# Modulation by feature tile from raw fp32 weights in four column groups, merged with the first projection

**Profile.** The page is one execution under the profiler, slowest core; times in us unless marked ns, Lnnn a source line. Parts: engine busy times, 40 slices in busy tenths (PEclk is TensorE's granted clock), DMA queues, the critical chain, the costliest instruction groups (busy, mean ns, idle before and its releaser), DMA issues.

```text
span 2889.5 us, 50557 instructions
## 1 busy us (share of the span) xinstructions
PE 2801.2 (97%) x15840; PEld 2427.4 (84%) x15840; DVE 1752.6 (61%) x3315; ACT 1385.8 (48%) x2600; POOL 614.4 (21%) x518
## 2 busy tenths in 40 slices
PE   7999999999998999998999999999999999999997
PEld 6987868887688989988999988888887888888886
DVE  6655455233575466767888755555556766666666
ACT  5432255223555455455444455555555555555553
POOL 0200000010000000000001878777712111111110
PEclk9999999999999999999999999999999999999998
DMA  9755534365255454455455677777767666666674
GB/s 341 276 166 177 189 116 135 105 250 201 98 197 180 158 190 161 165 181 191 166 176 176 175 188 191 189 190 189 191 203 262 216 216 220 213 220 217 212 245 143
DMA packets 184800, 554.39 MB, mean 192 GB/s; under 512 B 54000, under 2 KB 54048, under 8 KB 180624
## 3 DMA queue, kind: packets, MB, share of 16 engines
q1 hardware_dynamic: 132480, 481.37, 50.5%
q0 software_dynamic: 51664, 67.79, 9.5%
q10 hardware_dynamic: 576, 4.19, 0.4%
HBM read 532.17 MB, written 21.10 MB: 191 GB/s over the span
## 4 chain that ended last, share of the span: by engine, by line
PE 52%; DVE 1%; ACT 0%; issue 0%; ACTq 0%; DVEq 0%
PE PS L2158 12%; PE PS L162 11%; PE PS L163 11%; PE PS L164 11%; PE PS L2160 6%; PE PS L2129 0%; DVE hb L2497 0%; DVE w_lo L153 0%; DVE stats L2472 0%; DVE hb L2469 0%; DVE hb L2495 0%; PE PS L256 0%; DVE wj_lo L2217 0%; ACT L2250 0%; ACT w_hi L146 0%
## 5 line engine op out<-in xcount | busy, mean ns | idle before, releaser
L153 DVE TENSOR_TENSOR w_lo<-raw,w_hi 128x512 fp32r<-128x512 f32 x1690 | 1170.7, 714 | 775.9 <-ACT w_hi L146 769.2
L146 ACT ACTIVATE w_hi<-raw 128x512 fp32r<-128x512 f32 x1690 | 1025.3, 629 | 847.8 <-PE PS L164 794.3
L2158 PE MATMUL PS<-h,w_hi 128*128 128x512 f32 x1504 | 523.1, 392 | 2.0 <-DVE w_lo L153 2.0
L2071 POOL DMA_INDIRECT g_dram<-gt,spot x256 | 410.9, 1605 | 353.7 <-DVE gt L2420 237.4
L2160 PE MATMUL PS<-h,w_lo 128*128 128x256 f32 x1504 | 421.8, 280 | 0.0
L162 PE MATMUL PS<-w_hi,wj_hi 128*128 128x512 f32 x1024 | 400.0, 391 | 3.8 <-DVE wj_lo L2217 3.8
L163 PE MATMUL PS<-w_lo,wj_hi 128*128 128x512 f32 x1024 | 399.5, 390 | 0.0
L164 PE MATMUL PS<-w_hi,wj_lo 128*128 128x512 f32 x1024 | 399.4, 390 | 0.0
L2158 PEld LDWEIGHTS PS<-h,w_hi 128*128 128x128 f32 x1504 | 282.0, 187 | 64.3 <-DVE w_lo L153 2.4
L2160 PEld LDWEIGHTS PS<-h,w_lo 128*128 128x128 f32 x1504 | 285.1, 190 | 0.0
L162 PE MATMUL PS<-h,w_hi 128*128 128x256 f32 x800 | 228.3, 285 | 6.5 <-DVE w_lo L153 2.9
(11 more groups left out here) (366 smaller groups left out, 4354.2 us busy)
## 6 DMA issues: line engine op xcount, KB each, us to landing
raw<-in_u_s SPq DMA_DIRECT2D x256, 512.0 KB, 4.3
raw<-in_v SPq DMA_DIRECT2D x256, 512.0 KB, 5.2
raw<-in_w_in_s SPq DMA_DIRECT2D x112, 512.0 KB, 4.1
raw<-in_w_in_a SPq DMA_DIRECT2D x64, 512.0 KB, 4.2
raw<-in_w_in_b SPq DMA_DIRECT2D x64, 512.0 KB, 4.0
raw<-in_w_out_s SPq DMA_DIRECT2D x64, 512.0 KB, 4.3
raw<-in_w_mod_s SPq DMA_DIRECT2D x32, 512.0 KB, 3.9
raw_more<-in_w_mod_s SPq DMA_DIRECT2D x32, 512.0 KB, 5.0
```

Of the source, the lines that this page charges most:

```text
L146: act.activation(w_hi[m % 2][:, half], raw[:, m % NRAW, half], ACT.Copy).then_inc(hi_ready, 1)
L153: dve.tensor_tensor(w_lo[m % 2][:, half], raw[:, m % NRAW, half], w_hi[m % 2][:, half].bitcast(F), ALU.subtract).then_inc(lo_ready, 1)
L2071: pool.indirect_dma_start(g_dram, bass.IndirectOffsetOnAxis(spot[:, t, h, k:k + 1], 0), gt[:, t, h, k:k + 1], None, compute_op=ALU.add).th ...
L2158: pe.matmul(PS[:, 6 + j % 2, :], w_hi[m % 2][:, c], h_both[:, kk, :, :].rearrange("p a t -> p (a t)"), start=(kk == 0), stop=False)
```

**Timings so far.**

| | before |
|---|---|
| median of 3 runs | 2901.84 us |
| lowest and highest run | 2896.54, 2910.58 us |
| profiled execution, span | 2889.5 us |
| TensorE busy (share of the span) | 2801.2 us (97%) |
| VectorE, ScalarE busy | 1752.6, 1385.8 us |
| DMA in the first of 40 slices | 341 GB/s |
| mean DMA rate over the span | 192 GB/s |

**Reference program.**

```python
shift, scale, gate = split(silu(c) @ wm + bm, 3)                       # wm: 2048 x 6144
shift_c, scale_c = split(silu(c_ctx) @ wm[:, :4096] + bm[:4096], 2)
hx = rmsnorm(h, norm_g) * (1 + scale) + shift                          # 256 x 2048
hc = rmsnorm(ctx, norm_g) * (1 + scale_c) + shift_c                    # 256 x 2048
proj = hx @ wi                                                         # wi: 2048 x 8192
qa, ka, va, ga, qb, kb, vb, gb = split(proj, 8)                        # 1024 wide each
ka_c, va_c = split(hc @ wi[:, 1024:3072], 2)
...                                                                    # both attentions, w_out
h = h + gate * mixed
...                                                                    # final norm, second block
```

**Patch.** The modulation weights are laid out by feature tile: the four slabs of tile k hold the shift and the scale columns of that tile for all 2048 inputs. They are no longer rounded; each slab is the moving operand of four fp32 matmuls of 256 columns, whose stationary operand is 32 columns wide (`c_wide`) and whose outputs lie in four groups of 32 partitions of one PSUM bank. Two small matmuls (`pick`) sum the four groups and turn the row into columns. As soon as tile k of x is modulated and split, it is multiplied with its 128 rows of the first six of the eight key tiles of half a, which accumulate in six PSUM banks over k; their weights are loaded as 384 KB pieces (`w_key_s`). The stage then goes on with what is left of projection a (52 slabs, not 64); the gate sums move behind the q part, and `project` is kept for half b alone.

```diff
+N_WIN_A = 52; KB = 6
 # SyncE
+sp.dma_start(cin[:, :, :], io["c_cols"]).then_inc(c_in, 16)
+for t in range(4):
+    sp.dma_start(xs[:, t, :], io["x" if t < 2 else "ctx"][(t % 2) * P:(t % 2 + 1) * P, :]).then_inc(x_in[t], 16)
...
+for k in range(KT):
+    for n in range(4 * k, 4 * k + 4):
+        if n >= MOD_RING:
+            sp.wait_ge(mod_mm, n - MOD_RING + 1)
+        sp.dma_start(mod_slab(n), src_mod(n)).then_inc(mod_landed(n), 16)
+    if k:
+        keys_of(k - 1)
...
 # TensorE
-rows = c_rows[:, kk, :, :].rearrange("p w c -> p (w c)")
-pe.matmul(PS[:, 6 + i // 8 % 2, :], rows, w_hi[i % 2][:, col], start=(kk == 0), stop=False)
-pe.matmul(PS[:, 6 + i // 8 % 2, :], rows, w_lo[i % 2][:, col], start=False, stop=(kk == KT - 1)).then_inc(shift_mm, 1)
...
-for j in range(8):
-    last = pe.matmul(scale_at(k), mod_slab(m)[:, j * P:(j + 1) * P],
-                     cc[:, 8 * half + j, :, :].rearrange("p w c -> p (w c)"), ...)
+for g in range(16):
...
+    last = pe.transpose(PS[:, g % 6, k * P:(k + 1) * P], xs[:, t, kk * P:(kk + 1) * P], ident)
+def mod(k):
+    if k >= 2:
+        pe.wait_ge(scaled, k - 1)
+    for s in range(4):
+        n = 4 * k + s
+        pe.wait_ge(mod_landed(n), 16 * (n // MOD_RING + 1))
+        for j in range(4):
+            last = pe.matmul(PS[32 * j:32 * j + 32, 6 + k % 2, 0:T],
+                             c_wide[:, n % 4 * 4 + j, :, :].rearrange("p w r -> p (w r)"),
+                             mod_slab(n)[:, j * T:(j + 1) * T], start=(s == 0), stop=(s == 3))
+        last.then_inc(mod_mm, 1)
+def pick(k):
+    pe.wait_ge(row_out, k + 1)
...
+    for a in range(2):
+        last = pe.matmul(PS[:, 6 + k % 2, T + 2 * a:T + 2 * a + 2], srow[:, k % 2, a * P:(a + 1) * P], pick2[:, :],
+                         start=True, stop=True)
+    last.then_inc(picked, 1)
+def keys(k):
+    pe.wait_ge(x_split, k + 1)
...
+    for f in range(KB):
+        if f % (KB // 2) == 0:
+            pe.wait_ge(key_lo, 2 * k + f // (KB // 2) + 1)
+        c = slice(f * P, (f + 1) * P)
+        last = mm3(pe, PS[:, f, :], (w_hi[k % 2][:, c], w_lo[k % 2][:, c]), (x_hi[:, k, :], x_lo[:, k, :]), k == 0, k == KT - 1)
...
+mod(0)
+mod(1)
+pick(0)
+for k in range(KT):
+    if k + 2 < KT:
+        mod(k + 2)
+    if k + 1 < KT:
+        pick(k + 1)
+    keys(k)
...
 # ScalarE: four squares, four roots, half of the turned tiles; then
+for k in range(KT):
+    if k + 1 < KT:
+        key_round(k + 1)
+    if k + 2 < KT:
+        row_copy(k + 2)
+    if k + 1 < KT:
+        rounded(k + 1)
...
 # VectorE: four normalisations, half of the turned tiles; then
+key_split(0)
+for k in range(KT):
+    modulate(k)
+    x_rest(k)
+    if k + 1 < KT:
+        key_split(k + 1)
...
 # what is left of projection a, same stage: q (8 heads), keys 6 and 7, v, gate
+for n in range(HEADS):
...
+    feature_slab(pe, PS[:, 6 + n % 2, 0:T], None, m0 + 2 * n + half, half, x_hi, x_lo, slice(0, T))
...
+for u in range(2):
...
+    feature_slab(pe, PS[:, u, :], None, m0 + 16 + 2 * u + half, half, x_hi, x_lo, slice(0, 2 * T))
```

More of the change, by code:

```diff
@@ L411, in peer_block_kernel, with opening @@
             x_lo = buf("x_lo", [P, KT, 2 * T], R, late)
[L414 to L417, removed]
+            def opening(q_sb, k_sb, v_sb, g_sb, at, ph):
+                buf("rest_a", [P, 4 * D + KT * 2 * T - (3 * HEADS * T + 4 * WA)], F, ph)
+                xs = nc.alloc_sbuf_tensor_at("xs", [P, 4, D], F, offset=at)
+                xT = nc.alloc_sbuf_tensor_at("xT", [P, KT, 2 * T], F, offset=at + 4 * D * 4)
+                spare = at + 4 * (3 * HEADS * T + 4 * WA)
+                staged_q = nc.alloc_sbuf_tensor_at("staged_q", [P, 2, T], F, offset=spare)
+                staged_k = nc.alloc_sbuf_tensor_at("staged_k", [P, KB, T], F, offset=spare + 2 * T * 4)
+                roped = nc.alloc_sbuf_tensor_at("roped", [P, 2, 2, T], F, offset=spare + (2 + KB) * T * 4)
+                junk = nc.alloc_sbuf_tensor_at("junk0", [P, D], F, offset=at + 4 * D * 4 + 3 * D * 4)
+                wk_raw = nc.alloc_sbuf_tensor_at("wk_raw", [P, 3, KB * P], F, offset=H_OFFSET)
                 cin = buf("cin", [P, KT, 2], F, ph)
                 cex = buf("cex", [P, KT, 2], F, ph)
+                c_wide = buf("c_wide", [P, KT, 2, 16], F, ph)
                 lamv = buf("lamv", [P, 4, 64], F, ph)
@@ L436, in peer_block_kernel @@
[L436 to L454, removed]
+                exp_c, silu_c, sq, rms_asked, rms_given, normed, tr, tr_out, tr_outv, lam_asked, lam_given, picks_made = (
+                    sem(n) for n in ("exp_c", "silu_c", "sq", "rms_asked", "rms_given", "normed", "tr", "tr_out", "tr_outv",
+                                     "lam_asked", "lam_given", "picks_made"))
@@ new lines, in opening @@
+                mod_mm, row_out, picked, scaled, affine, x_round, x_split, key_hi, key_lo, key_mm, key_done = (
+                    sem(n) for n in ("mod_mm", "row_out", "picked", "scaled", "affine", "x_round", "x_split", "key_hi", "key_lo", "key_mm",
+                                     "key_done"))
+                q_staged, k_staged, permuted, rotated, turned, copied = (
+                    sem(n) for n in ("q_staged", "k_staged", "permuted", "rotated", "turned", "copied_a"))
+                gate_zero, gate_bias, gate_added = (sem(n) for n in ("gate_zero", "gate_bias", "gate_added"))
@@ L456, in peer_block_kernel @@
+                gate_landed = [sem(f"gate_landed{i}") for i in range(4)]
+                key_ready = [sem(f"key_ready{i}") for i in range(3)]
                 MOD_RING = 2 * NRAW
                 raw_more = nc.alloc_sbuf_tensor_at("raw_more", [P, NRAW, SLAB], F, offset=o_at)
+                gate_more = nc.alloc_sbuf_tensor_at("gate_more", [P, 2, SLAB], F, offset=o_at)
                 more_ready = [sem(f"more_ready{i}") for i in range(NRAW)]
+                m0 = base["a"]
+                HALF_KEYS = [slice(0, KB * P // 2), slice(KB * P // 2, KB * P)]
@@ L464, in mod_landed, with gate_slab, turn_of, perm_at @@
                     return raw_ready[n % MOD_RING] if n % MOD_RING < NRAW else more_ready[n % MOD_RING - NRAW]
[L466 to L477, removed]
+                def gate_slab(i):
+                    return gate_raw[:, i % 4, :] if i % 4 < 2 else gate_more[:, i % 4 - 2, :]
+                def turn_of(is_key, n):
+                    if n < 6:
+                        return 4 * (n // 2) + 2 * is_key + n % 2
+                    return 12 + 2 * is_key + n % 2
+                PERM_BANK = (0, 1, 2, 3, 4, 5, 0, 1, 2, 3, 4, 5, 2, 3, 2, 3)
+                def perm_at(x):
+                    return PS[:, PERM_BANK[x], 0:T]
+                TURNS = [(k, n) for j in (0, 2, 4) for k in range(2) for n in (j, j + 1)] + [(0, 6), (0, 7), (1, 6), (1, 7)]
                 with stage() as blk:
@@ L481, in _, with keys_of @@
                         sp.dma_start(cin[:, :, :], io["c_cols"]).then_inc(c_in, 16)
[L482 to L485, removed]
+                        for t in range(4):
+                            sp.dma_start(xs[:, t, :], io["x" if t < 2 else "ctx"][(t % 2) * P:(t % 2 + 1) * P, :])\
+                               .then_inc(x_in[t], 16)
+                        def keys_of(k):
+                            if k >= 3:
+                                sp.wait_ge(key_lo, 2 * (k - 3) + 2)
+                            sp.dma_start(wk_raw[:, k % 3, :], io["w_key_s"][k]).then_inc(key_ready[k % 3], 16)
+                        for k in range(KT):
[5 more added lines that the diff above has]
+                                keys_of(k - 1)
+                        keys_of(KT - 1)
                         for n in range(NRAW):
-                            place_free(sp, N_MOD - MOD_RING + n)
+                            sp.wait_ge(mod_mm, N_MOD - MOD_RING + n + 1)
                             sp.sem_inc(raw_ready[n], 16 * (N_MOD // NRAW - N_MOD // MOD_RING))
                             sp.dma_start(raw[:, n, :], src_a(n)).then_inc(raw_ready[n], 16)
+                        load_slabs(sp, src_a, m0, NRAW, N_WIN_A)
+                        load_slabs(sp, src_b, base["b"], 0, NRAW)
                     @blk.gpsimd
@@ L495, in _ @@
                         small_load(pool, cst[:, :], io["consts"][:, 0:C_KEEP])
+                        small_load(pool, lamv[:, :, :].rearrange("p a b -> p (a b)"), bcast(io["lam_in"]))
                         small_load(pool, csta[:, :], io["consts"][:, C_KEEP:C_ALL])
                         small_load(pool, bm[:, :], io["mod_cols"])
[L498 to L501, removed]
+                        pool.wait_ge(key_lo, 2 * KT)
@@ new lines, in _ @@
+                        pool.memset(gate_sum, 0.0).then_inc(gate_zero, 1)
+                        pool.wait_ge(gate_zero, 1)
+                        pool.dma_start(gate_sum[0:1, :], io["gate_bias"]).then_inc(gate_bias, 16)
+                        pool.wait_ge(mod_mm, N_MOD)
+                        for i in range(N_GATE):
+                            if i >= 4:
```

(248 more changed lines are left out.)

250 lines of the change are left out of this document (41 added, 209 removed).

**Effect.** Faster: a run takes 1.7% less time than it did.

| | before | after |
|---|---|---|
| median | 2899.19 us (4 runs) | 2850.40 us (4 runs) |
| lowest and highest run | 2894.44, 2910.58 us | 2847.31, 2854.81 us |
| profiled execution, span | 2889.5 us | 2851.5 us |
| first matmul of half a's attention | 410.64 us | 361.76 us |
| VectorE, ScalarE busy | 1752.6, 1385.8 us | 1710.4, 1348.0 us |

The ratio is 0.9826, 95% interval 0.9805 to 0.9847: 49 us less, where 27 were forecast; against ten further runs of the kernel before, with a median of 2895.78 us, it is 45 us. The place of the change can account for all of it: attention starts 48.9 us earlier. The two profiled spans differ by 38.0 us only, because behind that point the profiled execution of before was 10.9 us shorter (2478.9 against 2489.8 us) with the same 13728 matmul instructions on either side.

A forecast was written before the change was run, and what follows sets the result against it. TensorE was taken to bound the opening: start 33 + modulation 55 + keys 67 + picks and waits 10 = 165 us, 29 us earlier than 194, less 2 us for seams; predicted 2875 us, 8 times in 10 between 2846 and 2926 us.

The forecast's parts named there:

- the 194 of before: Opening and the six tiles' keys before the change, on TensorE: 126.7 + 67 = 194 us.
- how far the groups overlap: Modulation on TensorE: only neighbouring instructions of different groups overlap, so 64 slabs take 55 us.
- the DMA engines end just below it: Opening stage: loading 44.5 MB takes 113 to 132 us plus a pause, ending just below TensorE.
- Keys, picks and bank waits: Opening on TensorE: keys 67 us, sixteen picks and bank waits an estimated 10 us.
- The serial case: Modulation's column groups run one after the other: 109 us, stage ends near 219 us, kernel about 2926 us.
- Full overlap: Modulation's four column groups run fully at once: 27 us for 64 slabs, kernel about 2850 us.
- the 165 that went with 2875 us: End of the opening on TensorE: 33 + 55 + 67 + 10 = 165 us, 29 us earlier than 194.
- the seams: Rest of the projection after the opening: keeps its rate, with 2 us taken off the gain.

**Why the prediction was wrong in size.**

**The main cause of the gain.** Two things together: the modulation's raw fp32 matmuls run in four column groups at once, 1.87 us a feature tile and 30 us in all, and the key matmuls fill TensorE's time while the weights of the modulation come in. Neither half did it alone. With the interleaving but one column group, a tile took 7.02 us and the kernel 2929.87 us, more than the 2899 of before the change; with four groups but the key products behind the modulation, TensorE waited for weights at 406 GB/s and the kernel took 2892.28 us; with both it takes 2850.4 us. The dropped rounding is in all three, so it does not bring the gain by itself. Interleaving with the old modulation was not run: that took TensorE two times 1.70 and two times 1.01 us a tile, 87 us in all, and with 4.83 us of keys and picks a tile behind a start at 36.4 us the opening would, as an estimate, end near 36.4 + 16 x (5.4 + 4.8) = 200 us, no earlier than the 194 of before.

**The step that failed: how far the groups overlap.** The prediction reckoned that the two instructions of one fp32 matmul, which use the same group and follow each other, let only neighbours overlap, so 55 us between the serial 109 and the full 27. The trace shows four instructions starting within 0.02 us of each other and the next four some 0.22 to 0.24 us later, and a tile of 32 instructions in 1.87 us, 58 ns each against 213 ns for 256 columns in series: 16 tiles are 30 us, 25 less than forecast. The direct test is the kernel with two groups: 3.58 us a tile, 57 us in all, and it took 2873.1 us where 2875 were predicted for four. With one group the starts lie 0.216 us apart, one by one; with two they come in pairs, with four in fours. So the four that start together seem to lie in four different groups: first the first instruction of each of the four matmuls, then the second of each. The records do not name the group, so this order is inferred and not shown. The Trainium skill, TensorEngine Tiling (Array Packing), Theoretical Speedup, lists up to 4 times for a dimension of at most 32. The measured 7.02 / 1.87 = 3.8 agrees with it.

**What was right.** TensorE bounds the opening, and the DMA engines end just below it: with 3.8 MB less to load, the first q product, which ends the opening, started at 151.6 us against 150.6. Keys, picks and bank waits were put at 77 us; a round of 6.70 us less 1.87 us of modulation, 16 times, is 77.3 us. The serial case was put at 2926 us; with one group it was 2929.87 us. Full overlap was named as the other end, with about 2850 us.

**What was luck.** That these times came out so close. By the prediction's own terms the opening would end at 33 + 27 + 77 = 137 us with full overlap and at 219 us in series; it ended at 150.6 us and, with one group, at 227.9 us; with two groups it ended at 173.2 us and not at the 165 that went with 2875 us. Some 8 us that the rest of the projection took less than reckoned (below), and a median of 2899 and not 2902 us before, made up for most of that.

**Smaller terms, which nearly cancelled.** The modulation started at 36.4 us, not 33, and the first tiles cost some 7 us more than sixteen even rounds of 6.70 us: TensorE waited 1.51 us for the first tile's factors, then 1.6 us for weights, and at the end 0.82 us for the last tile's split. The first key matmuls started 0.43 us apart (48.99 and 49.41 us) instead of 0.23, as the granted clock read 0.50 from 45 to 50 us, the lower of its two levels (1.2 and 2.4 GHz), behind the first of these waits. So the opening ended at 36.4 + 16 x 6.70 + 7 = 150.6 us instead of 165. Against that, 2 us were to be lost at the seams, and 6 were won: without these 67 us of keys, the rest of the projection took 215 us before (126.67 to 408.66 us, less 67) and takes 209 us after (150.55 to 359.79 us). The rows of the rotary permutations before and after show where:

```profile
L873 PE MATMUL PS<-staged_a,csta x32: 377/379/483, 138.2 to 273.9; 128*128 128x256 f32 x32
its engine sat idle before it (us, times) until:
  ACT staged_a L789: 7.7, 12
```

```profile
L600 PE MATMUL PS<-staged_q,csta x16: 377/379/380, 164.8 to 207.5; 128*128 128x256 f32 x16
...
L600 PE MATMUL PS<-staged_k,csta x16: 377/379/379, 165.7 to 230.7; 128*128 128x256 f32 x16
its engine sat idle before it (us, times) until:
who waited for it (us, times):
  DVE roped L802: 10.4, 5
```

Before, each pair of permutations came right behind the product that it needs and TensorE (with its weight loads) sat idle for ScalarE's copy, 7.7 us in 12 waits; after, they stand one slab later and wait for nothing (the list of waits is empty). This is read from the two traces and was not run by itself.

**The sum.** From 126.7 + 67 = 193.7 us to 150.55 us is 43 us, the permutations and seams give 6, together the 49 us by which attention starts earlier and the median fell. The modulation itself gave more, 87 - 30 = 57 us of TensorE's time; part of that went to its later start, at 36.4 us behind the tokens and not at 12.2 us.

**What to carry to other kernels.**

A matmul with few output rows leaves column groups idle: spread over four groups of 32 PSUM partitions, raw fp32 matmuls went 3.8 times as fast here, which made it worth dropping the rounding into two fp32r parts (a slab takes TensorE 0.47 us, where a rounded one took 1.01 us). A stage that the DMA engines bound is a place for TensorE work that needs few bytes, here 67 us of key products; ask of each half of such a change what it brings alone, as here one gave 4 to 8 us and the other a loss. And when two engines both stand at full, take work from one of them: the time then tells which one set the pace.

**What the runs showed of the hardware.**

Time fell almost exactly with the number of column groups (7.02, 3.58, 1.87 us a tile), although the records of single instructions stay at about 380 ns: the distance of the starts, 0.216 us within one group, not the record's length, is the price. Going from 128-wide matmuls to 32-wide ones costs about 0.1 us: the last key matmul before a modulation took 60.48 - 60.16 = 0.32 us instead of 0.23, while before the change the one ahead of a raw 128-wide slab took 41.80 - 41.56 = 0.24 us. And with the key products behind the modulation the granted clock averaged 0.76 from 60 to 110 us, between its two levels of 1.2 and 2.4 GHz, where TensorE waited for weights again and again (busy 37 of 50 us); with one group it read 1.00 from 45 to 110 us, where the engine waited once, 1.5 us. While the DMA engines stood at 1.03 the lower clock cost nothing that shows; behind them it did, 2.5 us in the first twelve key matmuls, which started 0.43 us apart.
